# A hybrid decoder layer on eight cores: more staged products beside the inverse, a late piece split in attention, norm weights multiplied earlier

## The diff under test

1. `BEFORE_BACK` goes from 9 to 11 halves, and the slices beside the inverse from 164 to 200. The total is kept, so the steps of the delta rule share 36 slices fewer. SyncE stores and loads one more staged piece ahead of the inverse.
2. The last two tiles' diagonal blocks are stored from ScalarE's queue, each right behind its copies, and have a semaphore of their own.
3. Late piece 2 is split by ScalarE and VectorE in the last turns of attention. The buffers of pieces 2 and 3 trade places or move, piece 2 is loaded earlier, and pieces 6 and 7 are loaded during attention.
4. `x_own`, `g_ff` and `g_post` are loaded, and GpSimd's two products of norm weights are made, at the end of attention. `g_last` waits on the same semaphore as they do.
5. In late, VectorE's order is shifted by one piece: the low parts of pieces 6 and 8 come ahead of `merged_low(0)` and `merged_low(1)`. Ten `keep_busy` products follow the second transpose.

```diff
--- before.py
+++ after.py
@@ -694,13 +694,18 @@
         def pre_set(eng, name, t):
 
             eng.wait_ge(pre_act, PRE_ACT.index((name + "AB"[t % 2], t // 2)) + 1)
-        blk_stored, blk_loaded, out_loaded, first_loaded = (sem(n) for n in (
-            "blk_stored", "blk_loaded", "out_loaded", "first_loaded"))
+        blk_stored, last_stored, blk_loaded, out_loaded, first_loaded = (sem(n) for n in (
+            "blk_stored", "last_stored", "blk_loaded", "out_loaded", "first_loaded"))
         INVERTED, STORED = 1, 17
 
-        def blocks_in(eng, heads, lo, hi):
-
-            eng.wait_ge(blk_stored, 16 * hi)
+        def blocks_stored(eng, t, landed):
+
+            pre_set(eng, "blocks", t)
+            eng.dma_start(blk_in[t], D32[:, t]).then_inc(landed, 16)
+
+        def blocks_in(eng, heads, lo, hi, landed):
+
+            eng.wait_ge(landed, 16 * (hi - lo))
             for h in heads:
                 eng.dma_start(blA[32 * h + 4 * lo:32 * h + 4 * hi],
                               blk_in[lo:hi, :, h].rearrange("t (b j) i -> (t b) j i", j=SOLVED)).then_inc(blk_loaded, 16)
@@ -723,8 +728,8 @@
         POINTS = PRE + [f"{q}{n}" for q in range(PAIRS) for n in PE_STEPS]
         FILL = {"tokB": 14, "xzB": 6, "y5B": 6, "z5B": 6, "t5B": 6, "y6B": 6, "z6B": 3} | {n: 8 for n in SCAN}
         weights = [1, 17] * (PAIRS - 1) + [1, 24] + [FILL.get(n, 0.5) for q in range(PAIRS) for n in PE_STEPS]
-        BEFORE_BACK = 9 * PER_JOB
-        FIRST_SLICES, BESIDE_SOLVE, SOLVE_AT = 36, 164, POINTS.index("0tokB")
+        BEFORE_BACK = 11 * PER_JOB
+        FIRST_SLICES, BESIDE_SOLVE, SOLVE_AT = 36, 200, POINTS.index("0tokB")
         fixed, flexible = sum(weights[:TB]), sum(weights[TB:])
         SCALE = (SLICES - FIRST_SLICES - fixed - BESIDE_SOLVE) / flexible
         slices_after = [FIRST_SLICES + sum(weights[:i + 1]) if i < TB else
@@ -787,29 +792,19 @@
                 ts = slice(first_token(q), T)
                 sp.dma_start(staged[q][:, ts], staging[q % 2][:, ts]).then_inc(stored[q % 2], 16)
 
-            def blocks_stored(t):
-
-                pre_set(sp, "blocks", t)
-                sp.dma_start(blk_in[t], D32[:, t]).then_inc(blk_stored, 16)
-
             for piece in range(AHEAD_IN):
                 piece_in(piece)
             for t in (0, 1):
-                blocks_stored(t)
+                blocks_stored(sp, t, blk_stored)
             piece_out(0)
             piece_in(4)
-            for t in range(2, 6):
-                blocks_stored(t)
-            blocks_in(sp, range(GH), 0, 6)
-            for t in (6, 7):
-                blocks_stored(t)
-            blocks_in(sp, (0, 1), 6, 8)
-            piece_out(1)
-            piece_in(5)
-            piece_out(2)
-            piece_in(6)
-            piece_out(3)
-            piece_in(7)
+            for t in range(2, TB - 2):
+                blocks_stored(sp, t, blk_stored)
+            blocks_in(sp, range(GH), 0, TB - 2, blk_stored)
+            blocks_in(sp, (0, 1), TB - 2, TB, last_stored)
+            for q in range(1, 5):
+                piece_out(q)
+                piece_in(q + AHEAD_IN)
             sp.wait_ge(solved, INVERTED)
             sp.dma_start(blk_out, R[:]).then_inc(solved, 16)
             blocks_back(sp, 0, 0, 2, first_loaded)
@@ -818,7 +813,7 @@
             sp.wait_ge(ss_ok, GH)
             sp.wait_ge(gs_p, 1)
             sp.dma_start(consts[:, G_KEPT:o], A["c_nsa"]).then_inc(n_in, 16)
-            for piece in range(2 * AHEAD_IN, NST + AHEAD_IN):
+            for piece in range(2 * AHEAD_IN + 1, NST + AHEAD_IN):
                 if piece < NST:
                     piece_in(piece)
                 piece_out(piece - AHEAD_IN)
@@ -984,9 +979,11 @@
                 if q:
                     diagonal(2 * q - 1)
                 diagonal(2 * q)
+            blocks_stored(act, TB - 2, last_stored)
             diagonal(TB - 1)
+            blocks_stored(act, TB - 1, last_stored)
             catch_up("0tokA")
-            blocks_in(act, (2, 3), 6, 8)
+            blocks_in(act, (2, 3), TB - 2, TB, last_stored)
             halves_to(BEFORE_BACK)
             blocks_back(act, 1, 0, 2, first_loaded)
             for q in range(PAIRS):
@@ -1181,7 +1178,7 @@
 
 
         SLABS = 4
-        ring = [at(f"ring{i}", kb_at, [SLABS, 512]) for i, kb_at in enumerate((16, 160.5, 24, 168.5, 134.25, 152.5))]
+        ring = [at(f"ring{i}", kb_at, [SLABS, 512]) for i, kb_at in enumerate((16, 160.5, 168.5, 24, 134.25, 152.5))]
         NRAW, NSPLIT = len(ring), 4
         ring_in = [sem(f"ring_in{i}") for i in range(NRAW)]
         late_high, late_low, late_used = (sem(n) for n in ("late_high", "late_low", "late_used"))
@@ -1191,7 +1188,7 @@
 
             eng.wait_ge(late_low, i + 1)
 
-        late_hi = [at(f"late_hi{i}", kb_at, [SLABS, 512], F32R) for i, kb_at in enumerate((92.25, 124.25, 108.25, 8))]
+        late_hi = [at(f"late_hi{i}", kb_at, [SLABS, 512], F32R) for i, kb_at in enumerate((92.25, 124.25, 176.5, 8))]
         late_lo = [at(f"late_lo{i}", kb_at, [SLABS, 512], F32R) for i, kb_at in enumerate((100.25, 80.25, 0, 142.25))]
 
         def load_late(sp, i):
@@ -1294,11 +1291,16 @@
             SB.wait(sp, SU - 1, "prefix")
             load_late(sp, 1)
             SB.wait(sp, SU - 3, "turned")
-            load_late(sp, 3)
+            load_late(sp, 2)
             for i in range(N_GP - 4, N_GP):
                 load_gate(sp, i)
+                if i < N_GP - 2:
+                    load_late(sp, i - (N_GP - 4) + NRAW)
             UN.wait(sp, UALL - 1, "scores")
-            load_late(sp, 2)
+            sp.dma_start(x_own[:], x_v[OWN]).then_inc(gains_in, 16)
+            for g, name in ((g_ff, "g_ff_pre"), (g_post, "g_mix_post")):
+                sp.dma_start(g[:], bc(A[name], D)).then_inc(gains_in, 16)
+            load_late(sp, 3)
             UN.wait(sp, UALL - 1, "masked")
             for i in (4, 5):
 
@@ -1331,8 +1333,6 @@
                     low = nc.gpsimd.tensor_tensor(late_lo[i][:, j, cols], ring[i][:, j, cols],
                                                   late_hi[i][:, j, cols].bitcast(F32), ALU.subtract)
                 low.then_inc(late_low, 1)
-
-        def pool_late(pool):
 
             pool.wait_ge(gains_in, 48)
             nc.gpsimd.tensor_tensor(xg[:], x_own[:], g_ff[:], ALU.mult).then_inc(gains_ok, 1)
@@ -1698,6 +1698,10 @@
                         SB.wait(act, s - 4, "turned")
                     SB.done("copy", nc.scalar.activation(z, pair(1), ACT.Copy))
                 u = h - N0 - 2
+                if u == UALL - 1:
+                    act.wait_ge(late_high, 2)
+                    SB.wait(act, SU - 1, "turned")
+                    act_high(act, 2)
                 if during(u, UALL):
                     n = unit(u)[5]
                     UN.wait(act, u, "turned")
@@ -1772,6 +1776,10 @@
                 s, odd = divmod(h, 2)
                 if during(h - N0 - 3, UALL):
                     dve_weight(dve, h - N0 - 3)
+                if h - N0 - 3 == UALL - 1:
+                    UN.wait(dve, UALL - 1, "turned")
+                    dve.wait_ge(late_low, 2)
+                    dve_low(dve, 2)
                 if during(h - N0 - 4, UALL) and (h - N0) % 2:
                     dve_sum(dve, (h - N0 - 5) // 2)
                 if not odd and during(s - 6, SU) and s % 2 == 0:
@@ -1835,10 +1843,10 @@
         a_hi = [at(f"a_hi{i}", 40 + 4 * i, [4, P], F32R) for i in range(2)]
         a_lo = [at(f"a_lo{i}", 42 + 4 * i, [4, P], F32R) for i in range(2)]
         acts = [at(f"acts{i}", 48 + 2 * i, [4, P]) for i in range(2)]
-        g_post, g_ff, g_last = at("g_post", 199, [D]), at("g_ff", 180.5, [D]), at("g_last", 52, [D])
-        x_own, x1, xg = at("x_own", 116.25, [D]), at("x1", 120.25, [D]), at("xg", 203.25, [D])
+        g_post, g_ff, g_last = at("g_post", 199, [D]), at("g_ff", 120.25, [D]), at("g_last", 52, [D])
+        x_own, x1, xg = at("x_own", 116.25, [D]), at("x1", 108.25, [D]), at("xg", 203.25, [D])
         nrm, h2 = at("nrm", 88.25, [D]), at("h2", 64, [D])
-        junk = at("junk", 176.5, [D])
+        junk = at("junk", 112.25, [D])
         fin = scal(0, 12)
         (gains_in, out_done, y_high, y_low, m_ok, m_turned, m_high, m_low, rms_sum, rms_rt, rms_r,
          x1_ok, h2_ok, h2_turned, h2_high, h2_low, relu_ok, act_ok, act_turned, act_high_ok, act_low, o_ok) = (
@@ -1848,20 +1856,18 @@
         E_OUT, E_FF = U_OUT - U_BRANCH, U_FF - U_BRANCH
         e_up = {i: E_FF + n for n, (kind, i) in enumerate(FF_ORDER) if kind == "up"}
         e_down = {i: E_FF + n for n, (kind, i) in enumerate(FF_ORDER) if kind == "down"}
-        g_last_in, rms_both, gains_ok = sem("g_last_in"), sem("rms_both"), sem("gains_ok")
+        rms_both, gains_ok = sem("rms_both"), sem("gains_ok")
         HALVES = (slice(0, 512), slice(512, D))
         OUT_BANK, H2_BANK = (0, 2), (3, 1)
 
         def sp_late(sp):
-            sp.dma_start(x_own[:], x_v[OWN]).then_inc(gains_in, 16)
```

(25 more changed lines are left out.)

## The computation

```python
h = rms_norm(x, g_mix_pre)
(gq, gk, gv, gz, ga, gb, nq, nkv, ngate, sq, sk, sv, merge_logits) = split(h @ w_in)
y_a = gated_deltanet(gq, gk, gv, gz, ga, gb, ...)   # chunks of 64; inverse of a lower triangular 64x64 block per chunk and head
y_b = native_sparse_attention(nq, nkv, ngate, ...)  # compressed, selected and window keys, 8 heads
y_c = stick_breaking_attention(sq, sk, sv)          # 8 heads
gate = sigmoid(merge_logits)                        # 3 x 1024
merged = gate[0] * (y_a @ w_br_gdn) + gate[1] * (y_b @ w_br_nsa) + gate[2] * (y_c @ w_br_sb)
x = x + rms_norm(merged @ w_out, g_mix_post)
h = rms_norm(x, g_ff_pre)
x = x + rms_norm(square(relu(h @ w_ff1)) @ w_ff2, g_ff_post)
```

## The kernel as it stood

| what | value |
|---|---|
| median of 3 runs | 715.85 us |
| profiled execution, its own time | 712.12 us |
| its span, slowest core | 710.3 us |
| TensorE busy | 655.0 us (92%) |
| VectorE busy | 419.9 us (59%) |
| ScalarE busy | 297.4 us (42%) |
| GpSimd busy | 169.7 us (24%) |
| TensorE's waits for `late_lo` by VectorE, 555 to 640 us | 8.1 us in 3 |
| TensorE's wait for `staging` by ScalarE, 130 to 300 us | 10.5 us in 1 |
| GpSimd's products of norm weights, from 572.48 us | 3.72 us and 2.68 us |

### Its profile

How to read it: one execution, slowest core, us unless ns; L and a number is a source line. 1 busy time by engine, 2 the same in 40 slices (tenths; PEclk the granted TensorE clock), 3 DMA queues, 4 the chain that set the end, 5 groups by cost and what they waited for, 6 DMA issues and landing times.

```text
span 710.3 us, 9727 instructions; the slowest of 8 cores (704.1 to 710.3 us)
## 1 busy us (share of the span) xinstructions
PE 655.0 (92%) x3939; PEld 509.9 (72%) x3939; DVE 419.9 (59%) x585; ACT 297.4 (42%) x396; POOL 169.7 (24%) x202
## 2 busy tenths in 40 slices
PE   8899999999999679999999989879999877999996
PEld 6786668887888557878777746546666756878884
DVE  4715406356976813424342367996784497798894
ACT  5512134135441011121211266647744754677772
POOL 2322222246334322223230006270540030000000
PEclk9999999999999979999998999989999999999999
DMA  7826400001224151112207584621263597799980
GB/s 248 267 72 217 139 30 33 31 30 52 78 42 156 43 140 60 59 61 60 90 1 230 222 235 128 212 73 64 90 209 118 177 334 298 238 324 344 337 317 30
DMA packets 31086, 104.58 MB, mean 147 GB/s; under 512 B 11409, under 2 KB 12865, under 8 KB 24898
## 3 DMA queue, kind: packets, MB, share of 16 engines
q1 hardware_dynamic: 29728, 103.74, 44.8%
q10 hardware_dynamic: 1314, 0.23, 0.2%
HBM read 95.44 MB, written 8.52 MB: 146 GB/s over the span
## 4 chain that ended last, share of the span: by engine, by line
PE 69%; DVE 18%; ACT 5%; DMA 3%; issue 2%; ACTq 1%; SPq 1%; DVEq 0%
PE PS L756 14%; PE PS L257 14%; PE PS L1893 12%; PE PS L858 5%; PE PS L1238 4%; PE PS L489 3%; DVE late_lo L1879 3%; DVE R L1053 2%; DVE outer L1051 2%; PE PS L1581 2%; PE PS L1588 1%; PE PS L863 1%; PE PS L1604 1%; DMA gate_raw<-in_w_own 1%; PE PS L399 1%
## 5 line engine op out<-in xcount | busy, mean ns | idle before, releaser
L756 PE MATMUL PS<-hT_hi,w_hi 128*128 128x512 f32 (+1 forms) x224 | 89.8, 401 | 10.5 <-ACT staging L769 10.5
L235 POOL CAST w_hi<-w_raw 128x256 fp32r<-128x256 f32 (+1 forms) x74 | 38.1, 554 | 256.4 <-PE PS L756 139.0
L1879 DVE TENSOR_TENSOR late_lo<-ring,late_hi 128x2048 fp32r<-128x2048 f32 x40 | 93.2, 2341 | 8.4 <-ACT late_hi L1875 8.2
L756 PE MATMUL PS<-hT_lo,w_hi 128*128 128x512 f32 (+1 forms) x224 | 89.6, 400 | 0.0
L756 PE MATMUL PS<-hT_hi,w_lo 128*128 128x512 f32 (+1 forms) x224 | 89.1, 398 | 0.0
L1875 ACT ACTIVATE late_hi<-ring 128x2048 fp32r<-128x2048 f32 x40 | 76.0, 1913 | 17.9 <-PE PS L1893 10.1
L240 POOL TENSOR_TENSOR w_lo<-w_raw,w_hi 128x256 fp32r<-128x256 f32 (+1 forms) x74 | 77.7, 1077 | 1.9
L769 ACT ACTIVATE staging<-PS 128x512 f32<-128x512 f32 (+1 forms) x28 | 16.0, 575 | 120.5 <-PE PS L756 94.2
L257 PE MATMUL PS<-hT_hi,w_hi 128*128 128x512 f32 x144 | 58.3, 405 | 2.5 <-DVE hT_lo L314 2.5
L257 PE MATMUL PS<-hT_hi,w_lo 128*128 128x512 f32 x144 | 56.9, 395 | 0.0
L257 PE MATMUL PS<-hT_lo,w_hi 128*128 128x512 f32 x144 | 56.7, 394 | 0.0
(11 more groups left out here) (347 smaller groups left out, 1332.4 us busy)
## 6 DMA issues: line engine op xcount, KB each, us to landing
ring<-in_w_own SPq DMA_DIRECT2D x42, 1024.0 KB, 9.5
gate_raw<-in_w_own SPq DMA_DIRECT2D x24, 512.0 KB, 4.9
w_raw<-in_w_ctx SPq DMA_DIRECT2D x23, 512.0 KB, 4.2
own_raw<-in_w_own SPq DMA_DIRECT2D x4, 2048.0 KB, 12.0
staged<-staging SPq DMA_DIRECT2D x12, 512.0 KB, 5.2
xin<-in_x SPq DMA_DIRECT2D x8, 512.0 KB, 7.0
svraw<-staged SPq DMA_DIRECT2D x1, 2048.0 KB, 14.6
skT<-staged SPq DMA_DIRECT2D x2, 1024.0 KB, 7.8
```

Of the source, the lines that this page charges most:

```text
L235: cast = nc.gpsimd.tensor_copy(w_hi[b][:, ks], w_raw[b][:, ks])
L756: last = nc.tensor.matmul(PS[:, 6 + half, s.start - 512 * half:512], w[b][:, k, :], r[:, k, s], start=(n == 0), stop=(n == PER_JOB - 1))
L1879: nc.vector.tensor_tensor(late_lo[i % NSPLIT][:], ring[i % NRAW][:], late_hi[i % NSPLIT][:].bitcast(F32), ALU.subtract).then_inc(late_low, 1)
```

## A guess before measuring

TensorE, busy 92% of the span, was taken as the bound, its idle time as the target. Gains of 11 (delta rule) and 8.5 (late) less 2 (attention) made 17.5, about 16 after leak: 700 us, range 692 to 710.

## On the chip

The kernel now needs 3.0% less time.

The changed kernel took 691.12 us, the median of 4 runs (690.31 to 693.98), beside 715.22 us before (4 runs, 711.47 to 720.23): a ratio of 0.9695, 95% interval 0.967 to 0.9719, or 22 us of the 715.85 us stated above. Its slowest core, core 4 again, spans 692.2 us, 18.1 less than before; the medians of the two dies went from 706.6 and 708.2 us to 684.5 and 685.5. On a second chip, which ran four of the experiments, cores 4 to 7 had a lower granted clock than cores 0 to 3 in every run, of the kernel before too, so totals from there are compared only with each other and with cores 0 to 3.

The account below looks back on a forecast made before the run.

Parts of the forecast that it names:

- The stop beside the inverse: Staged products: TensorE's 10.50 us wait for ScalarE to empty a half, plus about 2.4 us of slower products, should vanish.
- The deduction for thinner filling: Later delta rule steps: 9% fewer products between them, so 1 to 3 us taken off for exposed chains.
- Late: Last stage: shorter TensorE waits for low parts and less work on VectorE, gain about 8 to 9 us.
- the two waits for low parts: Last stage: TensorE waits 3.76 and 3.70 us for low parts of late pieces, with VectorE as the limit.
- a split of 2.34 us: Last stage: one split, 2.34 us by the page's mean, leaves VectorE.
- the remainder: Last stage: about 2 us of TensorE's wait for the transposed halves must remain.
- The norm products: Last stage: a merge took 2.16 us and a split 4.44 while GpSimd multiplied norm weights, which the change moves out.
- The loss in attention: End of attention: VectorE's split ahead of a copy TensorE awaits, and GpSimd's two products before the barrier, lose 1 to 3 us.
- some leak: Whole kernel: some of the 17.5 us sum was expected to leak, leaving a gain of about 16 us.

Follow-up runs that it names:

- the delta rule's part: Kernel before with points 1 and 2 of the change and g_last on the shared semaphore: 715.50 us on the second chip, ratio 0.983.
- the late part: Kernel before with points 3, 4 and 5 of the change: 719.95 us on the second chip, ratio 0.9895.

## Review

### Why the prediction was right in kind and too small in size

**The main cause of the 22 us.** TensorE had almost the same work before and after and lost less time idle and at the lower clock. Most of it is the delta rule's part: its two stretches, inverse and scan, shrank by 14.7 us (227.3 to 212.6 us, median of the cores), above all since TensorE's stop of 10.50 us beside the inverse is gone, and with this part alone they took the same times to 0.1 us. Late's branch and output products and the start of its MLP shrank by 11.0 us (68.5 to 57.5). Alone, the delta rule's part cut the kernel by 1.7% and the late part by 1.05% (2.0% and 0.95% on cores 0 to 3 of that chip). The start and the end of attention gave 4.6 us back.

**The stop beside the inverse: right.** The prediction said that TensorE's stop of 10.50 us, and the 2.4 us of low clock behind it, end with two more halves emptied and 36 more products there. After the change 213 products run in 48.31 us without a stop. The stretch of the inverse took 4.4 us less with 36 more products in it, at 0.228 us each 8.2 us: 12.6 us in all, beside the 12.9 that the prediction read. The emptied halves alone don't do it: with eleven halves emptied and the old count of products, TensorE waited 4.60 us for the inverse to come back, and the delta rule was 10.2 us longer. The new count with the old nine halves wasn't tried; that it would stop again is argued from the wait, which was for a half. The two stores moved to ScalarE's queue weren't tried by themselves. In the median of the cores the inverse started 1.3 us earlier with them and the first ZC (the block that TensorE needs from it) was ready 0.8 us earlier, but it was ready 2.2 to 3.3 us before TensorE came to it, so nothing hangs on them in the changed kernel.

**The deduction for thinner filling: wrong, in its sign.** The prediction took 1 to 3 us off for chains exposed in the scan, since each step has 9% fewer products beside it, and so made the delta rule's part 11 us where 14.7 came. No new wait of weight was exposed: on core 4 TensorE's waits in the scan add to 2.5 us before and 1.7 after. Instead a second loss went that it had not seen. ZC and U are two blocks that VectorE makes for TensorE at each step. In the kernel before, the last ZC of the scan came late. VectorE, GpSimd, TensorE and a window of busy times (window, us, then PE, PEld, DVE, ACT, POOL busy, granted clock, DMA share, GB/s) of the kernel before, core 4:

```profile
370.62 0.67 DVE L1076 TENSOR_TENSOR ZC<-D,consts 128x256 f32<-128x256 f32 x1
371.22 0.94 DVE L1079 TENSOR_TENSOR U<-AC,consts 128x256 f32<-128x256 f32 x1
...
371.10 3.38 POOL L240 TENSOR_TENSOR w_lo<-w_raw,w_hi 128x256 fp32r<-128x256 f32 x4
...
371.35 0.44 PE L904 MATMUL PS<-ident,ZC 128*128 128x128 f32 x2 [0.61 <-DVE ZC L1076]
...
373.08 0.44 PE L904 MATMUL PS<-ident,ZC 128*128 128x128 f32 x2 [1.23 <-DVE ZC L1076]
...
375.00:380.00 5.00, 5.00 (x46) 3.84 (x41) 1.36 (x5) 0.79 (x3) 0.00 (x0) 0.50 0.50 121
```

and of the changed one:

```profile
360.26 0.42 DVE L1073 TENSOR_TENSOR ZC<-D,consts 128x256 f32<-128x256 f32 x1
360.60 0.42 DVE L1076 TENSOR_TENSOR U<-AC,consts 128x256 f32<-128x256 f32 x1
...
356.65 2.80 POOL L240 TENSOR_TENSOR w_lo<-w_raw,w_hi 128x256 fp32r<-128x256 f32 x4
...
360.73 0.44 PE L899 MATMUL PS<-ident,ZC 128*128 128x128 f32 x2 [0.70 <-DVE ZC L1073]
361.40 0.44 PE L899 MATMUL PS<-ident,ZC 128*128 128x128 f32 x2 [0.23 <-DVE ZC L1073]
```

GpSimd splits a staged piece when its buffer comes free, and that follows the count of products. Before, the split ran into ZC and U, which took up to 0.94 us instead of 0.42; TensorE waited 0.61 and 1.23 us, and the granted clock then was 0.50, the level of 1.2 GHz, for 5 us. With the changed count the split is over 0.8 us before ZC, and TensorE waits 0.70 and 0.23 us with the clock at 1.00. The scan shrank by 10.3 us where 36 products at 0.228 are 8.2: the other 2.1 us are put down to this. The count put back from 200 to 164 in the changed kernel brought the collision, the waits of 0.61 and 1.24 us and the window at 0.50 back, which shows it. The other cores agree: in the 24 core traces of the three kernels with 164 products beside the inverse, the scan's last U took 0.94 us and the clock fell to 0.50 behind it, and in the 40 of the five kernels with 200, it took 0.42 us and the clock stayed at 1.00 there. The Trainium skill, "SBUF — State Buffer", section "Who interferes with whom", has the rule: a VectorE instruction with two SBUF inputs contends with a GpSimd one that reads SBUF. The trace agrees: U reads two SBUF tiles and doubled in the kernel before, while `kd` and `vb`, which take one input from PSUM, kept 0.68 us beside the same split in the changed kernel.

**Late: right in mechanism, 8.5 us forecast, 11.0 measured.** The prediction said that the two waits for low parts, 3.76 and 3.70 us, would go, with 1.75 us of slow products behind the first, and that about 2 us must remain. These terms add to 7.2; for the rest of its 8 to 9 it named a split of 2.34 us that leaves VectorE, without a sum of what TensorE would see of it. The waits are gone, and 2.23 us of short products stand where the remainder was. What it left out are the slow products behind the second wait, first of the kernel before and then of the changed one:

```profile
595.44 7.29 PE PS L1893 x24
...
579.10 5.62 PE PS L1899 x24
```

That is 1.67 us, with the granted clock at 0.52 from 596 to 598 us before and at 1.00 after, and a third wait of 0.69 us went too. These rows are of core 4, whose stretch gave 10.0 us; the median of the eight is 11.0, since on other cores the first wait was up to 4.75 us. Of the parts, the old order alone costs 2.3 us, and the norm products alone 2.4 us of late's time; if the parts add, some 3 us of the 7.9 us (67.4 to 59.5, each with one part of the change alone, on the second chip) are left for the split moved into attention and the ten products meant to hold the clock, which weren't tried apart. The size also depends on the chip: on the first the clock was granted in full through the changed stretch, on the two others, with no wait either, it was 0.81 for a part of it and the stretch took 59.5 us.

**The norm products: overrated.** The prediction gave the collision of VectorE with GpSimd's two products of norm weights as a reason for the late waits. It was one: beside them a merge took 2.16 us instead of 0.69 and a split 4.44 instead of 2.29. But the products collide wherever they meet work of VectorE. At the end of attention, VectorE and GpSimd of the changed kernel:

```profile
541.71 2.46 DVE L1756 TENSOR_SCALAR wdiag<-ident,small 128x128 f32<-128x128 f32 x1 [3.04 <-PE PS L1608]
544.09 0.28 DVE L1764 COPY scaled_out<-PS 128x128 f32<-128x128 f32 x1
544.40 0.29 DVE L1765 TENSOR_TENSOR scaled_out<-PS,scaled_out 128x128 f32<-128x128 f32 x1
544.73 1.93 DVE L1767 TENSOR_TENSOR oallT<-oallT,scaled_out 128x128 f32<-128x128 f32 x1
...
541.73 2.36 POOL L1338 TENSOR_TENSOR xg<-x_own,g_ff 128x1024 f32<-128x1024 f32 x1 [20.04 <-DMA g_post<-in_g_mix_post]
544.17 2.35 POOL L1340 TENSOR_TENSOR g_ff<-g_ff,g_post 128x1024 f32<-128x1024 f32 x1
```

`wdiag` takes 2.46 us instead of 0.35 and ends as the first product ends (544.17 and 544.09); `oallT` takes 1.93 instead of 0.29 and ends as the second does (546.66 and 546.52). TensorE waited 2.43 us for it. The Trainium skill, "SBUF — State Buffer", section "Terms", calls the ports that VectorE and GpSimd share an exclusive lock held for a whole instruction. These ends agree with it, and so do the two operations between, which read PSUM and kept 0.28 and 0.29 us. With the products back in late the end of attention was 1.5 us shorter and late 2.4 us longer, so the move is worth 1.0 us.

**The loss in attention: 2 us forecast, 4.6 measured.** Its end lost 1.8 us, as forecast; the norm products and the split cause it, since the end took 79.5 us with the delta rule's part alone. Its start lost 2.8 us in the median, which the prediction had not in its sum. TensorE's timeline of core 0 of the changed kernel:

```profile
404.23 3.78 PE L1235 MATMUL PS<-gate_raw,h_own 128*128 128x512 f32 x4 [5.53 <-DMA gate_raw<-in_w_own]
```

and the window around it:

```profile
400.00:410.00 10.00, 5.78 (x13) 3.20 (x14) 8.15 (x9) 1.09 (x2) 0.00 (x0) 0.66 1.00 258
```

The DMA engines are busy all of these 10 us, TensorE waits 5.53 us for a gate weight, and the granted clock is 0.66 on average. Four cores of that execution had waits of 3.0 to 5.5 us there and ended at 688.2 to 692.2 us, the four others 0.0 to 0.5 us and 678.6 to 681.2 us. Before, three cores waited 2.3 to 2.9 us. Which cores it is changes from run to run, and the slowest one sets the time. The wait goes with the delta rule's part: summed over the eight cores it was 6.1 to 8.3 us in the traces of the three kernels with the old count of products beside the inverse, the otherwise changed one among them (7.0), and 12.2 to 17.9 us in the five with the new count. There is one trace of each, and which transfers crowd each other there wasn't followed.

**The number.** 700 us was forecast, from a sum of 17.5 us less some leak, and 691.12 came, 0.9 us under the range's lower edge of 692; the ratio on the forecast's base of 715.85 us gives 694.0. The steps put right, 14.7 and 11.0 less 4.6, make 21.1 us. That the sum missed this by only 3.6 us is in part luck: the gains were set 3.7 and 2.5 us too low and the loss 2.6 us too low, and these errors partly cancel. The leak of 1.5 us that was taken off had no row behind it and didn't show.

### What to carry to other kernels

A stop of TensorE costs its length and the slow products behind it, and both come back when the stop goes. When an in-order engine serves two others, look for the next limit as well: here the emptied halves without the added products gave 4.5 of the 14.7 us. VectorE and GpSimd collide where their programs happen to meet (0.94 us for an operation of 0.42), so a count moved in one place can make or mend a collision 100 us later; to move the work only moves the collision, unless it goes to where the other engine is idle.

### What the runs showed of the hardware

TensorE's granted clock fell to 0.50 for 5 us behind two waits of only 0.61 and 1.23 us, among short products of 64 and 128 columns. It did so in all 24 core traces where the second wait was 0.90 to 1.24 us, and in none of the 40 where it was about 0.23. The waits were not in the list of things to fix, and with the clock behind them they cost about 2 us.

The clock also differs from chip to chip at the same work: from the first down product to the last product the changed kernel took 73.9 us on the first chip and 81.5 on the third (granted clock 1.00 and 0.81 to 0.89 in most windows of 10 us of core 0), with the ratio to the kernel before almost the same, 0.9695 and 0.9719.
